# The first layer's attention units of a head in the order of query tiles 0, 2, 1, 3

## The diff under test

The list of units that all engines run through has, for the first layer, each head's query tiles in another order. The second layer's list stays as it was.

```diff
         def units2(l):
-            return [(h, q) for h in range(HEADS) for q in range(TT if l == 0 else LT)]
+            return [(h, q) for h in range(HEADS) for q in ((0, 2, 1, 3) if l == 0 else (0, 1))]
```

## The program it belongs to

```python
def diff_attend(q, k, v, lam):
    s = jnp.einsum('bqhcd,bkhcd->bchqk', q, k).astype(jnp.float32) * (ATT_HEAD_DIM ** -0.5)
    p = jax.nn.softmax(s, axis=-1)
    a = p[:, 0] - lam * p[:, 1]
    return jnp.einsum('bhqk,bkhe->bqhe', a.astype(v.dtype), v)

# in diff_attention, SEQ = 256 latent and 256 context tokens
k_all = jnp.concatenate([k_l, k_c], axis=1)
v_all = jnp.concatenate([v_l, v_c], axis=1)
...
o_c = post(diff_attend(q_c, k_c, v_c, lam)) if with_ctx_out else None
```

## Baseline

| | |
|---|---|
| median of 3 runs | 2636.26 us (2635.76 to 2637.47) |
| span of the profiled execution | 2637.3 us |
| busy: TensorE / its weight loads | 2498.4 us (95%) / 2178.1 us (83%) |
| busy: VectorE / ScalarE / GpSimd | 1216.2 us (46%) / 1127.8 us (43%) / 1493.0 us (57%) |
| from 600 to 698 us, of 98.0 us: TensorE / VectorE / ScalarE / GpSimd busy | 86.74 / 69.42 / 60.40 / 0.00 us |
| granted TensorE clock and data rate there | 0.98, 262 GB/s |

### Its profile

The page is one execution under the profiler, slowest core; times in us unless marked ns, Lnnn a source line. Parts: engine busy times, 40 slices in busy tenths (PEclk is TensorE's granted clock), DMA queues, the critical chain, the costliest instruction groups (busy, mean ns, idle before and its releaser), DMA issues.

```text
span 2637.3 us, 39465 instructions
## 1 busy us (share of the span) xinstructions
PE 2498.4 (95%) x15396; PEld 2178.1 (83%) x15396; DVE 1216.2 (46%) x2583; ACT 1127.8 (43%) x2371; POOL 1493.0 (57%) x1318
## 2 busy tenths in 40 slices
PE   7999999998899999999999999989989999888998
PEld 6679997885688888888878787888868888788998
DVE  3545502226737888773342112122464888743210
ACT  2345533115526776773032002042364667544532
POOL 1018765760354554544965788764234666656875
PEclk9999999999899999999989999989999999999999
DMA  7566453227532222215323333333444322264564
GB/s 205 176 189 178 126 154 106 82 95 256 180 96 65 78 56 67 72 49 158 98 64 96 96 96 96 90 102 96 160 148 120 88 80 80 81 175 136 185 160 112
DMA packets 388967, 313.00 MB, mean 119 GB/s; under 512 B 12576, under 2 KB 374082, under 8 KB 387778
## 3 DMA queue, kind: packets, MB, share of 16 engines
q1 hardware_dynamic: 385874, 297.75, 38.4%
q10 hardware_dynamic: 2352, 12.59, 1.2%
q0 software_dynamic: 576, 0.43, 0.2%
HBM read 303.40 MB, written 7.34 MB: 118 GB/s over the span
## 4 chain that ended last, share of the span: by engine, by line
PE 73%; POOL 9%; DVE 9%; issue 5%; ACT 2%; DMA 2%; POOLq 1%; SPq 0%; DVEq 0%; ACTq 0%
PE PS L696 35%; PE PS L1073 10%; POOL rounded L2647 9%; PE PS L754 5%; PE PS L1080 3%; PE PS L719 3%; DVE mid_a L2390 2%; PE PS L1201 2%; PE PS L1114 2%; PE PS L654 2%; PE PS L1123 2%; PE PS L992 1%; PE PS L1004 1%; PE PS L904 1%; DVE mid_v L2444 1%
## 5 line engine op out<-in xcount | busy, mean ns | idle before, releaser
L2647 POOL TENSOR_TENSOR rounded<-ring,rounded 128x512 fp32r<-128x512 f32 (+1 forms) x872 | 1112.0, 1307 | 775.0 <-ACT rounded L1326 446.2
L696 PE MATMUL PS<-rounded 128*128 128x256 f32 (+1 forms) x6864 | 1149.9, 330 | 26.2 <-DVE rounded L2584 8.1
L696 PEld LDWEIGHTS PS<-rounded 128*128 128x128 f32 x6864 | 1028.4, 192 | 142.5 <-issue 10.5
L2670 POOL TENSOR_TENSOR rounded<-ring,constants 128x512 fp32r<-128x512 f32 x216 | 229.3, 1092 | 274.8 <-PE PS L696 142.6
L1073 PE MATMUL PS<-rounded 128*128 128x512 f32 (+1 forms) x1536 | 347.2, 383 | 11.6 <-POOLq L2617 6.5
L1073 PEld LDWEIGHTS PS<-rounded 128*128 128x128 f32 x1536 | 277.9, 190 | 67.5 <-POOLq L2617 6.8
L1326 ACT ACTIVATE rounded<-ring 128x2048 fp32r<-128x2048 f32 (+1 forms) x99 | 180.0, 1822 | 157.9 <-DMA ring<-in_w_mlp_dram 59.4
L2390 DVE SCALAR_TENSOR_TENSOR mid_a<-PS,V,mid_a 128x510 f32<-128x510 f32 (+3 forms) x256 | 182.2, 714 | 28.7 <-ACT mid_a L1655 21.2
L1693 ACT ACTIVATE rounded<-constants,big 128x128 fp32r<-128x128 f32 x384 | 150.2, 391 | 0.0
L1693 ACT ACTIVATE rounded<-constants,mid_v 128x128 fp32r<-128x128 f32 x384 | 150.1, 391 | 0.0
L1080 PE MATMUL PS<-rounded 128*128 128x256 f32 x1152 | 147.8, 286 | 0.0
(11 more groups left out here) (261 smaller groups left out, 3061.4 us busy)
## 6 DMA issues: line engine op xcount, KB each, us to landing
ring<-in_w_mlp_dram SPq DMA_DIRECT2D x64, 1024.0 KB, 5.5
ring<-in_w_in_dram SPq DMA_DIRECT2D x56, 1024.0 KB, 5.4
ring<-in_ada_w_dram SPq DMA_DIRECT2D x48, 1024.0 KB, 5.3
ring<-in_w_in_dram SPq DMA_DIRECT2D x81, 512.0 KB, 4.1
ring<-in_w_up_dram SPq DMA_DIRECT2D x44, 512.0 KB, 5.2
ring<-in_w_ssd_o_dram SPq DMA_DIRECT2D x16, 1024.0 KB, 5.9
ring<-in_w_out_dram SPq DMA_DIRECT2D x12, 1024.0 KB, 5.0
ring<-in_w_down_dram SPq DMA_DIRECT2D x16, 704.0 KB, 4.7
```

The source lines that it names most:

```text
L696: mm = pe.matmul(PS[:, b, 0:cols], w[:, k, m * P:(m + 1) * P], x(half * kt + k), start=(half == 0 and k == 0 and n_pass == 0), stop=(half ...
L2647: ins = pool.tensor_tensor(lo[:, r], raw[:, r], hi[:, r], ALU.subtract)
L2670: ins = pool.tensor_tensor(hi[:, r], raw[:, r], ones[:, 0:1].broadcast_to([P, 512]), ALU.mult)
```

## A guess before measuring

The prediction took TensorE to bound three steps of a head and VectorE the fourth; about 0.75 us saved a head, 6 us over eight, entered as 2636.3 - 5.8 = 2630.5 us, between 2626 and 2635.

## On the chip

Run time stayed within half a per cent, down by 0.32%.

| | before | after |
|---|---|---|
| median | 2637.23 us (2635.76 to 2642.07, 6 runs) | 2628.43 us (2625.65 to 2633.18, 6 runs) |
| ratio | | 0.9968, 95% interval 0.9955 to 0.9981 |
| span of the profiled execution | 2637.3 us | 2623.9 us (its own time: 2625.65 us) |
| TensorE busy | 2498.4 us (95%) | 2492.6 us (95%) |
| VectorE / ScalarE / GpSimd busy | 1216.2 / 1127.8 / 1493.0 us | 1212.1 / 1126.9 / 1494.1 us |

The ratio stands for 8.4 us, with 5.0 to 11.9 us as its interval. The two profiled executions are 13.4 us apart; the stretches of both spans show where that lies. First before: most of the stretch ahead of the attention, the attention from the first scores to the last scaled output, the long middle, and the last part. Columns: stretch, its length, busy time of each engine, granted clock of TensorE, share and rate of the DMA.

A forecast was written before the change was run, and what follows sets the result against it.

The forecast's parts named there:

- Where the loss sat: First layer's attention, step after query tile 3, without modulation rows: VectorE's 2.67 us against TensorE's 1.45 us, about 1.2 us lost a head.
- What remains: Same step in the new order: VectorE waits for the long output, 2.8 us against 2.34 us, a loss of about 0.45 us.
- The other turns stay TensorE's: The other three steps of a head keep their 1.00 us of modulation rows, and TensorE still bounds them.
- The rival that would have made the kernel slower: Alternation makes VectorE's chain limit every step, about 3.2 us, 12.8 us a head, 2640 us; no chance of its own given.
- A head's saving: Each head of the first layer's attention, at about 12.3 us, saves about 0.75 us.
- The sum over the heads: Eight heads save 6 us; the start, one long reduce fewer, and the tail, one long output more, about cancel.
- The gain passes through: What follows the attention waits for its last output, so the gain passes whole: 2636.3 - 5.8 = 2630.5 us.

## Looking back

### Why the prediction was right in the main, and where it was rough

The main cause of the gain: in the old order, each head's turn without modulation rows (the turn after query tile 3, the last of the head) left TensorE 1.45 us of work beside 2.67 us of VectorE's chain of row maximum, output scaling and weights. In the new order the same turn holds a long output and long scores (of tiles that see 512 keys, not 256), 2.34 us of TensorE's work, and takes 2.82 us, so the wait shrinks from about 1.2 to about 0.5 us. A head went from 12.36 to 11.55 us in the trace; seven such waits, as the last head has no next one, are 5.7 us, and the attention took 5.7 us less (103.6 to 97.9 us).

- **Where the loss sat.** The prediction put it in the turn after query tile 3, the only one without modulation rows. That was right: with the old order kept and the rows moved from tile 2's turn to tile 3's, a head took 11.34 us; and of two equal cuts in VectorE's reduces (256 keys in place of 512, in the old order), that for tile 1, whose reduce stands in that turn, saved 0.39 us a head, that for tile 0 nothing (12.37 us).
- **What remains.** The prediction gave the turn without rows 2.8 us in the new order, against 2.34 us of TensorE's work, since the scaling of the long output stands ahead of the weights in VectorE's queue. It measured 2.82 us, and the chain shows that scaling (L2297, 0.35 us) as the piece that waits for TensorE's output. Whether putting the weights ahead of the scaling would remove the rest of the wait wasn't tried.
- **The other turns stay TensorE's.** Forecast so, and 2.74, 3.32 and 2.67 us long, with no piece of VectorE's in the chain. The rival that would have made the kernel slower, VectorE as the limit in every turn at 12.8 us a head, did not come.
- **A head's saving.** 0.75 us was forecast, 0.81 us measured. The old head was put at about 12.3 us, and most took 12.36 us.
- **The sum over the heads.** Eight savings, 6 us, were forecast, and 0.2 us of that was left off without a reason given. The wait before the change stood seven times in the chain, and from the last head's first transposes to the end of the attention the new order takes 0.3 us more. That the attention's 5.7 us meet the forecast 5.8 us so closely is in part luck: a saving put too low and a count put too high cancel.
- **The gain passes through.** Right: from the last scaled output on, the next 1650 us of the program take the same time before and after, to 0.2 us.
- **The time.** 2630.5 us was forecast from a median of 2636.3 us; 2628.43 us was measured in 6 runs and 2630.33 us in 10 more. The first comparison's 8.8 us between the medians is more than the attention gave; the ratio of the 10 runs to 31 of the kernel before stands for 5.5 us, and both intervals (5.0 to 11.9 and 2.6 to 8.7 us) hold the attention's 5.7 us. What the forecast did not reckon with is that the rest of the kernel takes different times in different executions: in the three traces of before and after the change, the last part, 281 to 287 us long, was the largest such piece.

The Trainium skill's page "Perfetto Trace Analysis", section "Optimization Strategy", advises finding the gaps of the engine that one optimizes for, and what blocks execution there. The trace agrees here: TensorE's share of busy time is 95% before and after, and what paid was to shorten a wait of about 1.2 us for VectorE that came in seven heads.

### What to carry to other kernels

In a software pipeline, add up each engine's work turn by turn, not only per loop: here filler work (the modulation rows) hid VectorE's slow chain only in the turns in which it stood. If one turn has no filler, try the heaviest work of the waiting engine there, or move the filler to where the other engine's chain is long: moving the rows alone brought a head from 12.36 to 11.34 us, the new order to 11.55 us. And a gain of 6 us in 2600 needs the trace's own stretch beside the times, for the rest of the kernel can differ by as much from run to run.

### What the runs showed of the hardware

The same kernel's time went with TensorE's granted clock over the run. Of the 31 runs of the kernel before, the three with a mean clock of 0.971 average 2642.1 us and the three with 0.977 average 2633.5 us. The two traces of the changed kernel are 2623.9 and 2630.3 us long, and their last parts, where the instructions are the same, 280.9 us at a clock of 0.97 and 287.3 us at 0.96.

The Trainium skill's page "TensorE: Matmul & The Clock Gate", section "What's actually happening", says that TensorE's clock has two levels, 1.2 and 2.4 GHz, and that the number of slow matmuls with which one and the same kernel begins differs from run to run. No run here shows this for the kernel's beginning. Over the whole run the clock does differ here: the 31 runs have mean clocks from 0.971 to 0.977.
